# SSD decays in four-head steps, with the token's part as a bias of the exponentials

### Which function is being tuned?

```python
acum = jnp.cumsum(dt * a_neg, axis=2)
seg = acum[:, :, :, None] - acum[:, :, None]           # i, j
decay = jnp.exp(jnp.where(lower, seg, -jnp.inf))
cb = jnp.einsum('bcign,bcjgn->bcijg', cmat, bmat)
xdt = x * dt[..., None]
y_diag = jnp.einsum('bcijgh,bcjghp->bcighp', cb[..., None] * decay, xdt)
```

### What does the change do?

The token's own parts are put together once: the gates' tile `g_dt` holds ln(dt) - acum[j] instead of dt, with dt kept at 1e-30 or more. A step's minimum is min(acum[i], acum[j]), taken for four heads by one operation; the exponential is taken per head with `g_dt` as its bias, which gives dt[j] * exp(min(acum[i] - acum[j], 0)); the product with the scores is again one operation for four heads.

```diff
@@ ScalarE, in the projection @@
                             nc.scalar.activation(sg[:, 0, :, :], sg[:, 1, :, :], ACT.Exp)
+                            nc.scalar.activation(sg[:, 2, :, 0:32], g_dt, ACT.Ln)
@@ ScalarE, the SSD steps @@
                 act.wait_ge(seg_ready, n + 1)
+                if n == 0:
+                    act.wait_ge(decay_bias, 1)
...
-                nc.scalar.activation(seg[n % 3], seg[n % 3], ACT.Exp).then_inc(dec_ready, 1)
+                for d in range(2):
+                    for h in range(4):
+                        hh = 16 * d + 4 * u + h
+                        last = nc.scalar.activation(seg[n % 3][:, d, h, :], seg[n % 3][:, d, h, :], ACT.Exp, bias=g_dt[:, t, hh:hh + 1])
+                last.then_inc(dec_ready, 1)
@@ VectorE, the gates @@
-            V.tensor_copy(g_dt, sg[:, 5, :, 0:32])
+            V.tensor_scalar(g_dt, sg[:, 5, :, 0:32], 1e-30, None, ALU.max)
...
+            V.tensor_tensor(g_dt, sg[:, 2, :, 0:32], cums[:, :, 0:32], ALU.subtract).then_inc(decay_bias, 1)
@@ VectorE, seg_part @@
                 for d in range(2):
-                    for h in range(4):
-                        hh = 16 * d + 4 * u + h
-                        last = V.tensor_scalar(seg[n % 3][:, d, h, :], ps[:, 2 * (n % 2) + d, h * P:(h + 1) * P], cums[:, t, hh:hh + 1], 0.0,
-                                               ALU.subtract, ALU.min)
+                    hh = 16 * d + 4 * u
+                    last = V.tensor_tensor(seg[n % 3][:, d, :, :], ps[:, 2 * (n % 2) + d, :].rearrange("p (h i) -> p h i", h=4),
+                                           cums[:, t, hh:hh + 4].unsqueeze(2).to_broadcast([P, 4, P]), ALU.min)
@@ VectorE, m_part @@
                 for d in range(2):
-                    for h in range(4):
-                        hh = 16 * d + 4 * u + h
-                        last = V.scalar_tensor_tensor(seg[n % 3][:, d, h, :], seg[n % 3][:, d, h, :], g_dt[:, t, hh:hh + 1], cbm[:, d, g, :],
-                                                      ALU.mult, ALU.mult)
+                    last = V.tensor_tensor(seg[n % 3][:, d, :, :], seg[n % 3][:, d, :, :], cbm[:, d, g, :].unsqueeze(1).to_broadcast([P, 4, P]), ALU.mult)
```

More of the change, by code:

```diff
@@ L227, in hybrid_step @@
         dec_ready = sem("dec_ready")
+        decay_bias = sem("decay_bias")
         ssd_m_ready = sem("ssd_m_ready")
```

### What does the profiler show before the change?

The page is one execution under the profiler, slowest core; times in us unless marked ns, Lnnn a source line. Parts: engine busy times, 40 slices in busy tenths (PEclk is TensorE's granted clock), DMA queues, the critical chain, the costliest instruction groups (busy, mean ns, idle before and its releaser), DMA issues.

```text
span 1236.3 us, 21464 instructions
## 1 busy us (share of the span) xinstructions
PE 1121.7 (91%) x8981; PEld 736.6 (60%) x8981; DVE 551.6 (45%) x1062; ACT 300.7 (24%) x640; POOL 232.0 (19%) x179
## 2 busy tenths in 40 slices
PE   3599999998697889999899789999999999999996
PEld 1499999997454589999655575333333333333332
DVE  1776776333985356567510341333333222222223
ACT  2333334346221223555200122000000000000002
POOL 0354555341132122222000101000000000000000
PEclk9799999898896999999999759999999999999999
DMA  9632333225024420010400446999999999999993
GB/s 363 216 137 69 136 137 129 75 71 219 18 91 187 171 71 3 4 38 4 154 1 1 202 189 273 425 423 425 426 426 427 424 425 426 425 426 424 424 425 126
DMA packets 52460, 279.20 MB, mean 226 GB/s; under 512 B 6529, under 2 KB 13953, under 8 KB 32929
## 3 DMA queue, kind: packets, MB, share of 16 engines
q1 hardware_dynamic: 49136, 271.66, 54.4%
q0 software_dynamic: 3248, 6.45, 1.5%
HBM read 278.61 MB, written 4.72 MB: 229 GB/s over the span
## 4 chain that ended last, share of the span: by engine, by line
PE 71%; DMA 15%; DVE 9%; ACT 3%; issue 1%; SPq 0%; DVEq 0%; ACTq 0%
PE ps L651 18%; DMA ring_b<-in_w_up 15%; PE ps L1024 14%; PE ps L892 7%; PE ps L1040 5%; PE ps L1054 4%; PE ps L818 3%; PE ps L830 2%; PE ps L827 2%; PE ps L608 2%; DVE temp L1513 1%; DVE temp L1494 1%; PE ps L721 1%; PE ps L741 1%; PE ps L750 1%
## 5 line engine op out<-in xcount | busy, mean ns | idle before, releaser
L651 PE MATMUL ps<-h_hi,w_split 128*128 128x392 f32 x800 | 214.4, 349 | 12.4 <-DVE h_lo L1402 12.4
L651 PEld LDWEIGHTS ps<-h_hi,w_split 128*128 128x128 f32 x800 | 148.5, 190 | 16.7 <-issue 13.2
L651 PE MATMUL ps<-h_lo,w_split 128*128 128x392 f32 x400 | 137.3, 343 | 0.0
L522 POOL TENSOR_TENSOR w_split<-ring_a,w_split 128x1024 fp32r<-128x1024 f32 x46 | 110.8, 2408 | 107.4 <-ACT w_split L1122 107.4
L1040 PE MATMUL ps<-mix,temp 128*64 128x512 f32 x256 | 112.8, 594 | 13.6 <-ACT temp L1343 13.6
L1024 PE MATMUL ps<-ring_b,temp 128*64 128x512 f32 x512 | 113.1, 593 | 7.0 <-DMA ring_b<-in_w_up 7.0
L1024 PE MATMUL ps<-ring_a,temp 128*64 128x512 f32 x512 | 113.4, 595 | 1.2 <-ACT temp L1335 1.2
L1040 PE MATMUL ps<-kv,temp 128*64 128x512 f32 x256 | 113.3, 595 | 0.0
L1054 PE MATMUL ps<-temp 128*128 128x512 f32 x192 | 92.8, 619 | 0.0
L1024 PEld LDWEIGHTS ps<-ring_b,temp 128*64 128x64 f32 x512 | 40.4, 137 | 78.4 <-issue 78.4
L1412 DVE SCALAR_TENSOR_TENSOR temp<-ps,pc,temp 128x388 f32<-128x388 f32 x136 | 84.6, 622 | 4.8
(11 more groups left out here) (280 smaller groups left out, 1595.7 us busy)
## 6 DMA issues: line engine op xcount, KB each, us to landing
ring_a<-in_w_gate SPq DMA_DIRECT2D x32, 2048.0 KB, 15.4
ring_b<-in_w_up SPq DMA_DIRECT2D x32, 2048.0 KB, 18.3
kv<-in_w_down SPq DMA_DIRECT2D x32, 1024.0 KB, 21.2
mix<-in_w_down SPq DMA_DIRECT2D x32, 1024.0 KB, 19.2
ring_a<-in_w_in SPq DMA_DIRECT2D x11, 2048.0 KB, 7.7
ring_a<-in_w_ada SPq DMA_DIRECT2D x6, 2048.0 KB, 9.8
ring_b<-in_w_ada SPq DMA_DIRECT2D x6, 2048.0 KB, 18.3
ring_a<-in_w_out SPq DMA_DIRECT2D x2, 2048.0 KB, 14.3
```

The lines of the kernel that those rows point to most:

```text
L522: nc.gpsimd.tensor_tensor(w_split[:, n % 4, 1, :, :], slots[slot_of[load]][:, :, c:c + P], w_split[:, n % 4, 0, :, :].bitcast(fp32), ALU.s ...
L651: last = nc.tensor.matmul(ps[:, 2 + n % 3, 0:ROW], w[:, k, :], h[:, k, :], start=(k == 0 and x == 0), stop=(k == KD - 1 and x == 2))
```

### How fast was the old version?

| | |
|---|---|
| median of three runs | 1242.05 us |
| profiled execution, its own time | 1238.15 us |
| its span | 1236.3 us |
| TensorE busy | 1121.7 us (91%) |
| VectorE busy | 551.6 us (45%) |
| ScalarE busy | 300.7 us (24%) |
| GpSimd busy | 232.0 us (19%) |
| a step's exponential on ScalarE, 128x1024, L1202 | 1053 ns, x12 |
| chain of waits of the span | PE 71%, DMA 15%, DVE 9%, ACT 3% |

### Faster or slower?

The edit saved 1.1% of the run time.

The changed kernel takes 1226.74 us (median of four runs, 1225.68 to 1228.44), the kernel before 1240.86 us over its four runs. The ratio is 0.9893, 95% interval 0.9874 to 0.9911: 11 to 16 us faster, and faster than the forecast range of 1230.5 to 1239.5.

The account below looks back on a forecast made before the run. VectorE was taken to bound the first SSD steps, TensorE those from 346 to 367 us. Gains of 10 and 1.5 us, less 3 and 0.3, left 8 us: 1234.2 us, range 1230.5 to 1239.5.

Parts of the forecast that it names:

- VectorE's time per step: In the SSD steps, minimum and product become two 128x512 operations each, 1.38 us: some 2 us less per step, five times.
- The longer exponentials: ScalarE's eight exponentials per SSD step take 2.2 us, 1.1 more; the first two products wait for them: 3 us off.
- First part of the sum: Five SSD steps on VectorE's path gain 2.0 us each, less 3 us for the first two products' wait: 7 us.
- The last steps: After 367 us, with minimum and product in series at the last SSD steps, 1.5 us come back.
- GpSimd as a danger only: In eight SSD steps GpSimd holds the product 2 us; 16 us lost against 8 gained, about 1250 us; slower: 0.05.
- The new logarithm and subtraction: The gates' new logarithm and subtraction cost about 0.3 us.

### Why was the prediction wrong?

The forecast was 1234.2 us, 8 us faster than before; measured were 1226.74 us, 14 us faster. The direction and the place were right: VectorE paced the first SSD steps, and 11.0 of the 12.4 us between the profiled spans are there when those steps end. The size was off by almost half.

**Main cause.** The change does two things of similar size. It shortens VectorE's own work in the first steps, and it moves VectorE's and GpSimd's long operations so that they hold each other up less; such an overlap is called a meeting. With GpSimd's multiplication of `c_dec` cut to almost nothing in both kernels, they stand at 1229.39 and 1223.94 us: 5.5 us of the 14 are left (6.8 by the ratios), and in the traces 7.1 of the 11.0 us at the end of the SSD steps. Cutting it makes the kernel before 10.3 us faster (9.2 by the ratio) and the changed one about 3 us. In none of the traces does TensorE wait for GpSimd in these steps; what the cut takes away is what GpSimd does to VectorE, with TensorE's waits for VectorE and its lower clock after such a wait.

**The step that failed.** The forecast gave the meetings no term of their own. It named them as a danger for the changed kernel, and did not ask what the kernel before already paid for them. In their place the runs show that the kernel before pays about 10 us for them and the changed one about 3. That the meetings fell out in favour of the change was luck; nothing in the change or in the forecast aimed at it.

**VectorE's time per step (forecast: 2.0 us less, five times).** The minimum fell from 2.16 to 1.28 us per step. The product fell from 2.18 to 1.29 us where it runs alone; the 2.54 us that the forecast took were a mean over twelve steps, two of which had met GpSimd (4.28 and 4.38 us). That makes 1.77 us per step. With both operations split per head again, but dt still moved into the bias, the kernel took 1234.97 us, with the minimum alone in four-head steps 1231.25, with the product alone in them 1230.56. So both halves matter, and part of the product's gain is not the batching: eight 128x128 products without dt as operand take 1.70 us instead of 2.18.

**The longer exponentials (forecast: 3 us taken off, as the first two products wait for them).** Right in kind for the first product only. It starts at 309.17 us after the change and at 309.60 before it, though VectorE is ready earlier: it waits 3.85 us for ScalarE, and the second product waits for nothing. Of the 3.85 us, 2.5 are an earlier start of VectorE (299.90 and 302.41 us) that no operation of the change accounts for: from 290 to 302 us TensorE's granted clock was 0.72 in the profiled execution before and 1.00 in the one after. What the forecast did not have is the other wait: TensorE, idle for 4.74 us for the same exponentials, then ran 16 matmuls in 3.78 us, at the lower of its two clocks (2.05 us before), and VectorE waited 1.34 us for them. The exponentials need not be its only source: with GpSimd's multiplication cut short the kernel before took 3.60 us there as well. Eight exponentials took 2.44 us, where 2.2 were forecast. The Trainium skill, page "ScalarE: Activation LUTs", section "What ACT_TABLE_LOAD costs", gives about 280 ns + 0.833 ns per element for an activation with a per-partition bias and an overlap of some 93 ns between neighbours; that is an estimate of 387 ns for one and 2.44 us for eight, and the trace agrees (390 ns, 2.44 us).

**First part of the sum (forecast: 5 x 2.0 - 3 = 7 us).** At the end of the stretch that VectorE paces, the y products of step 4 start 6.3 us earlier (343.74 and 337.48 us), and TensorE's modulation products keep that unchanged up to step 7. The number was met partly by luck: with GpSimd's multiplication cut short in both kernels the same products start only 4.5 us apart (339.83 and 335.37 us). The rest is meetings: two dodged (the state scaling of step 3 took 3.43 us before and 1.38 after, the product of step 4 took 4.28 and 1.29) and one new one (a y multiplication, 0.42 before and 2.50 after, for which TensorE waits 4.39 us).

**The last steps (forecast: 1.5 us come back behind 367 us).** This term was too small: 4.7 us came (11.0 less 6.3), and 2.6 with GpSimd's multiplication cut short in both kernels (7.1 less 4.5). The y products of step 8 start 9.3 us earlier, 3.0 more than those of step 7: before the change TensorE waited 2.98 us there for a y multiplication that took 2.12 us beside GpSimd instead of 0.42. The next 1.5 us are a balance: shortly after that wait TensorE fell to its lower clock, so that the 16 matmuls of the last cumulated sums took 3.78 us where they take 2.05 after the change; the changed kernel in turn waits 1.21 us for the next y multiplication, behind a product of 3.44 us that met GpSimd.

**GpSimd as a danger only (forecast: about 1250 us at the worst).** The one meeting that the forecast quoted, the product of 4.28 us, was itself a price of the kernel before, lying in the stretch that VectorE paces. The expected new meetings did come: products of 3.44, 3.05 and 3.45 us instead of 1.29 in the last three steps, and of 1.49, 2.14 and 1.73 us in the steps with modulation products, where they were hidden behind TensorE's work. The sum of all became smaller, not larger.

**The mechanism of a meeting.** In these traces a VectorE operation with two SBUF inputs is 1.6 to 2.2 us longer when it starts beside a GpSimd multiplication of 2.33 to 2.86 us and has most of it ahead, and 0.2 to 0.9 us longer when it falls into its end. It goes on when GpSimd is done: the y multiplication of 2.12 us ended at 372.31 us and that of 2.50 us at 331.08, both 0.28 us after GpSimd's multiplication. An operation with a PSUM input kept its time: in the changed kernel a minimum took its usual 1.29 us from 337.59 us on, while GpSimd worked from 336.79 to 339.14. The Trainium skill, page "SBUF — State Buffer", section "Who interferes with whom", states the rule: a VectorE instruction with two SBUF inputs contends with a GpSimd instruction that reads SBUF, since its second input comes through the read interface that the two share, and one with at most one SBUF input, outside the two-port modes, does not. The traces agree.

**The new logarithm and subtraction (forecast: 0.3 us).** Not isolated by any run; the transposes of x ahead of the first step begin 0.5 us later than before (291.1 and 290.6 us), which may be these operations or chance.

**What stays open.** The forecast's terms (7, 1.5 and -0.3 us) add up to 8.2 us, against the 11.0 at the end of the SSD steps. The rest of the 14 us lies outside the steps: 1.4 us are between the profiled executions behind them, and the medians are 14.1 us apart where the profiled executions are 12.5; no run explains these. The forecast also started from 1242.05 us, the median of three runs, where four gave 1240.86. The distance without GpSimd's work has a wide interval (ratios 0.9902 to 0.9949 and 0.984 to 0.9903 to the kernel before), so the split into two parts is rough. What one exponential per step would save is open as well: 1224.37 us, not clear of 1226.74. Stages behind the SSD steps differed by up to 2.8 us between executions of unchanged code.

### What carries over to other kernels?

Before a faster engine is priced, look in the old trace for operations that take 2 us longer in some places than in others, and see which engine works beside them: such meetings are part of the old time, and a shift of one microsecond can remove them as well as make them. Take the time of the undisturbed instance as the price, count the meetings apart, and give the range room on both sides for them. An operand that can go into the bias of an activation saves VectorE time even if nothing is batched (here 1.70 us instead of 2.18 per step), and costs ScalarE time: one activation per head took 2.44 us per step instead of 1.05.

### What did the runs show of the hardware?

- A VectorE product of 128x128 fp32 from two SBUF tensors costs 1.70 us for eight when it has no further operand, and 2.18 us for eight with a per-token scalar as third operand. A 128x512 operation with a broadcast operand took 0.69 us, with both inputs in SBUF as well as with one in PSUM, as much as an addition of that size without one (0.69 us, one input in PSUM).
- TensorE's granted clock differed between kernels in a stretch whose code is the same: over the last 32 us ahead of the output projection it was 0.95 in the kernel before, 1.00 in the changed one and 0.90 in the changed one with GpSimd's work cut. The half clock of 1.2 GHz shows in single groups, as in the 3.78 us against 2.05 us for the same 16 matmuls, after TensorE had waited 2.98 us for VectorE shortly before, and in the changed kernel for the same number of matmuls right after it had waited 4.74 us for ScalarE.
